# A two-layer transformer stack in float32: three split-weight slots, longer loops, down units of eight blocks, and two up units per row block

## The edit

There are three slots for split weights instead of two, and the loops take 12 units instead of 4. A down unit has 8 blocks instead of 11, so an output tile of 22 blocks ends inside a unit in most cases; its load is cut into pieces, its end is told by a semaphore of its own, and its PSUM tile is one of four instead of two. The down stages are no longer looped. In the two up stages that follow a residual boundary, TensorE takes each row block for units 0 and 1 together.

```diff
-RAW, SPL = 4, 2
+RAW, SPL, LOOP = 4, 3, 12
-PHASES = [("in_a", 19, 8), ("out_a", 8, 8), ("up_a", 44, 8), ("down_a", 16, 11),
+PHASES = [("in_a", 19), ("out_a", 8), ("up_a", 44), ("down_a", 22), ("in_b", 23), ("out_b", 8),
...
+def pieces(name, u):
+    if name[:4] != "down":
+        return [(0, WU, u, 0)]
+    cuts = sorted({WU * u, WU * u + WU} | {c for c in range(0, KD * KF, KH) if WU * u < c < WU * u + WU})
+    return [(a - WU * u, b - WU * u, a // KH, a % KH) for a, b in zip(cuts, cuts[1:])]
...
-            loops = (last - first) // 4
+            loops = (last - first) // LOOP
...
         def peel_of(p):
-            return 8 if p[:4] == "down" else 4
+            return COUNT[p] if p[:4] == "down" else 4
...
-                    act.wait_ge(unit_done, n - SPL + 1 + 4 * i)
-                act.activation(whi[n % SPL][:, 0:cols], raw[n % RAW][:, 0:cols], ACT.Copy).then_inc(hi_done, 1)
+                    act.wait_ge(unit_done, n - SPL + 1 + LOOP * i)
+                act.activation(whi[n % SPL][:, :], raw[n % RAW][:, :], ACT.Copy).then_inc(hi_done, 1)
...
+            def two_units(p, e):
+                for k in range(KD):
+                    operand_ready(p, k)
+                    for u in range(2):
+                        last = block_mm(p, u, k, u, k == 0, k == KD - 1)
+                        if k == KD - 1:
+                            last.then_inc(unit_done, 1)
+                    squares(e, k)
...
-                    pe_.wait_ge(lo_done, n + 1 + 4 * i)
+                    pe_.wait_ge(lo_done, n + 1 + LOOP * i)
                     if up:
-                        m, half = u // 2, u % 2
-                        bank = m % 2
...
-                        if half == 0 and m >= 2:
-                            pe_.wait_ge(evac[p], m - 1 + 2 * i)
-                        for j in range(KH):
-                            r = half * KH + j
-                            last = three(ps[:, bank, :], slot, j, tile(ahi, r), tile(alo, r),
-                                         half == 0 and j == 0, half == 1 and j == KH - 1)
+                        for j in range(WU):
+                            m, r = (WU * u + j) // KF, (WU * u + j) % KF
+                            if r == 0 and m >= 4:
+                                pe_.wait_ge(evac[p], m - 3)
+                            if m == 0 and r == KF - 1:
+                                pe_.wait_ge(hid["alo"], pair_base[up] + KF)
+                            last = three(ps[:, m % 4, :], slot, j, tile(ahi, r), tile(alo, r), r == 0, r == KF - 1)
+                            if r == KF - 1 and j < WU - 1:
+                                last.then_inc(down_done, 1)
...
+                    if p in ("up_b0", "up_b1") and u < 2:
+                        if u == 0:
+                            pe_.wait_ge(lo_done, n + 2)
+                            two_units(p, e)
+                        return
```

More of the change, by code:

```diff
@@ L33 @@
 KF = FF // P
-KH = KF // 2
+WU = 8
 EPS = 1e-6
@@ L45, with raw_loaded @@
 GW = D // NPOOL
-RAW, SPL = 4, 2
-PHASES = [("in_a", 19, 8), ("out_a", 8, 8), ("up_a", 44, 8), ("down_a", 16, 11),
-          ("in_b", 23, 8), ("out_b", 8, 8), ("up_b0", 44, 8), ("down_b0", 16, 11),
-          ("pool", 2, 8), ("up_b1", 44, 8), ("down_b1", 16, 11)]
-FIRST, COUNT, BLOCKS, ORDER = {}, {}, {}, [p[0] for p in PHASES]
+RAW, SPL, LOOP = 4, 3, 12
+PHASES = [("in_a", 19), ("out_a", 8), ("up_a", 44), ("down_a", 22), ("in_b", 23), ("out_b", 8),
+          ("up_b0", 44), ("down_b0", 22), ("pool", 2), ("up_b1", 44), ("down_b1", 22)]
+FIRST, COUNT, ORDER = {}, {}, [p[0] for p in PHASES]
 _n = 0
-for _name, _c, _b in PHASES:
-    FIRST[_name], COUNT[_name], BLOCKS[_name] = _n, _c, _b
+for _name, _c in PHASES:
+    FIRST[_name], COUNT[_name] = _n, _c
     _n += _c
+KH = KF // 2
+def pieces(name, u):
[3 more added lines that the diff above has]
+    return [(a - WU * u, b - WU * u, a // KH, a % KH) for a, b in zip(cuts, cuts[1:])]
+LOADS = [len(pieces(_name, _u)) for _name, _c in PHASES for _u in range(_c)]
+def raw_loaded(n):
+    return 16 * sum(LOADS[n % RAW:n + 1:RAW])
+DOWN_END = {(KF * (m + 1) - 1) // WU: m for m in range(KD)}
+DOWN_INNER = [m for m in range(KD) if KF * (m + 1) % WU]
+DOWN_BASE = {"down_a": 0, "down_b0": len(DOWN_INNER), "down_b1": 2 * len(DOWN_INNER)}
 FLOW = [("norm", 0), ("gemm", "in_a"), ("mix_a", 0), ("gemm", "out_a"), ("norm", 1), ("gemm", "up_a"),
@@ L95, in sem @@
             return ctx.enter_context(nc.semaphore(name))
-        raw = [sb(f"raw{i}", [P, KH * P]) for i in range(RAW)]
-        whi = [sb(f"whi{i}", [P, KH * P], f32r) for i in range(SPL)]
-        wlo = [sb(f"wlo{i}", [P, KH * P], f32r) for i in range(SPL)]
+        raw = [sb(f"raw{i}", [P, WU * P]) for i in range(RAW)]
+        whi = [sb(f"whi{i}", [P, WU * P], f32r) for i in range(SPL)]
+        wlo = [sb(f"wlo{i}", [P, WU * P], f32r) for i in range(SPL)]
         x = sb("x", [P, KD * S])
@@ L197, in build @@
         hi_done, lo_done, unit_done = sem("hi_done"), sem("lo_done"), sem("unit_done")
+        down_done = sem("down_done")
         evac = {p: sem(f"evac_{p}") for p in names}
@@ L239, in build @@
         mix_unit = FIRST["in_b"]
-        def split_cols(n):
-            return next(BLOCKS[p] * P for p in ORDER if FIRST[p] <= n < FIRST[p] + COUNT[p])
         def units(eng, first, last, peel, step):
@@ L249, in units @@
             first = max(first, peel)
-            loops = (last - first) // 4
+            loops = (last - first) // LOOP
             if loops >= 2:
                 with eng.Fori(0, loops) as i:
-                    for u in range(first, first + 4):
+                    for u in range(first, first + LOOP):
                         step(u, i)
-                first += 4 * loops
+                first += LOOP * loops
             for u in range(first, last):
@@ L332, in _, with load @@
             for p in names:
-                n0, cols = FIRST[p], BLOCKS[p] * P
-                def load(u, i, p=p, n0=n0, cols=cols):
+                n0 = FIRST[p]
+                def load(u, i, p=p, n0=n0):
                     n = n0 + u
                     if n >= RAW:
[L339 to L342, removed]
+                        sp.wait_ge(lo_done, n - RAW + 1 + LOOP * i)
+                    for first, end, t, c in pieces(p, u):
+                        sp.dma_start(raw[n % RAW][:, first * P:end * P],
+                                     weights[p][bass.ds(t + LOOP * i, 1), :, c * P:(c + end - first) * P]
+                                     .rearrange("a p c -> (a p) c")).then_inc(raw_ready[n % RAW], 16)
                     if n == 0:
@@ L346, in load @@
                             sp.dma_start(x[:, m * S:m * S + S], xT[:, m * S:m * S + S]).then_inc(ld_x[m], 16)
-                units(sp, 0, COUNT[p], 4, load)
+                units(sp, 0, COUNT[p], peel_of(p), load)
             for m in range(KD):
@@ L439, in _, with split_hi @@
         def _(act):
-            def split_hi(n, i, cols):
-                act.wait_ge(raw_ready[n % RAW], 16 * (n // RAW + 1 + i))
+            def split_hi(n, i):
+                act.wait_ge(raw_ready[n % RAW], raw_loaded(n) + 16 * LOOP // RAW * i)
                 if n >= SPL:
-                    act.wait_ge(unit_done, n - SPL + 1 + 4 * i)
-                act.activation(whi[n % SPL][:, 0:cols], raw[n % RAW][:, 0:cols], ACT.Copy).then_inc(hi_done, 1)
+                    act.wait_ge(unit_done, n - SPL + 1 + LOOP * i)
+                act.activation(whi[n % SPL][:, :], raw[n % RAW][:, :], ACT.Copy).then_inc(hi_done, 1)
             def evacuate(p, u, i):
@@ L455, in evacuate, with normalized @@
                 elif p[:4] == "down":
-                    if u % 2:
-                        act.wait_ge(unit_done, n + 1 + 4 * i)
-                        normalized(p, u // 2, 2 * i, (u // 2) % 2, None)
+                    if u in DOWN_END:
+                        m = DOWN_END[u]
+                        if m in DOWN_INNER:
+                            act.wait_ge(down_done, DOWN_BASE[p] + DOWN_INNER.index(m) + 1)
+                        else:
+                            act.wait_ge(unit_done, n + 1)
+                        normalized(p, m, m % 4, None)
                 elif p[:3] == "out":
                     act.wait_ge(unit_done, n + 1)
-                    normalized(p, u, 0, u % 4, None)
-            def normalized(p, m, i, bank, scale):
+                    normalized(p, u, u % 4, None)
+            def normalized(p, m, bank, scale):
                 if p in XMODE:
-                    act.wait_ge(evac[p], m + 1 + i)
+                    act.wait_ge(evac[p], m + 1)
                 if m >= 2:
-                    act.wait_ge(sq_used, sq_base[p] + m - 1 + i)
-                src = tile(x, m + i) if p in XMODE else ps[:, bank, :]
+                    act.wait_ge(sq_used, sq_base[p] + m - 1)
+                src = tile(x, m) if p in XMODE else ps[:, bank, :]
                 scale = 1.0 if scale is None else scale
```

(99 more changed lines are left out.)

## The program it belongs to

```python
x = x + concat([o_gla, o_swa]) @ w_out              # first block
u = causal_dwconv(rms_norm(x) @ w_up); a, b = split(u)
x = x + (silu(a) * b) @ w_down
for layer in range(2):                              # layer 0: attention mixer, layer 1: pooling mixer
    x = x + rmsnorm(mixer(rmsnorm(x, g[0])), g[1])
    h = rmsnorm(x, g[2])
    x = x + rmsnorm((silu(h @ w_gate) * (h @ w_up)) @ w_down, g[3])
```

## Where the time went without the edit

| | before |
|---|---|
| time, median of 3 runs | 1910.89 us (1888.91 to 1921.81) |
| profiled execution | 1905.15 us, its span 1903.4 us |
| TensorE busy | 1821.3 us, 96% |
| VectorE busy | 832.5 us, 44% |
| ScalarE busy | 686.9 us, 36% |
| TensorE in the chain that ended last | 90% |
| mean granted TensorE clock | 0.956 |
| memory traffic | 142.72 MB, mean 75 GB/s |

### One profiled run, no edit

One profiled execution on the slowest core, in us unless ns is written; L12 is line 12 of the kernel. 1 busy time (PEld: TensorE's weight loads), 2 busy tenths in 40 slices (PEclk: granted clock), 3 DMA queues, 4 the chain that ended last, 5 costly groups with the idle time before them and its releaser, 6 DMA issues.

```text
span 1903.4 us, 22596 instructions
## 1 busy us (share of the span) xinstructions
PE 1821.3 (96%) x8378; PEld 1421.7 (75%) x8378; DVE 832.5 (44%) x1244; ACT 686.9 (36%) x1124; POOL 30.7 (2%) x86
## 2 busy tenths in 40 slices
PE   8899889999999999999998899999998899999996
PEld 6576677888888887766666678888886678888885
DVE  3443256777743333332223454444323644444323
ACT  4533334444432224344333442332222633332221
POOL 1000000000000200000000000000002000000000
PEclk9999799999999998898897999999998899999998
DMA  4111022323322331000000222233322022233221
GB/s 158 56 45 45 23 82 78 106 89 99 116 94 100 104 115 38 13 23 23 12 23 12 89 66 93 94 99 111 107 91 67 22 78 89 98 99 113 96 90 44
DMA packets 37761, 142.72 MB, mean 75 GB/s; under 512 B 4496, under 2 KB 4656, under 8 KB 37440
## 3 DMA queue, kind: packets, MB, share of 16 engines
q1 hardware_dynamic: 36288, 138.43, 22.0%
q0 software_dynamic: 688, 2.31, 0.6%
q10 hardware_dynamic: 720, 1.10, 0.2%
HBM read 139.72 MB, written 2.10 MB: 75 GB/s over the span
## 4 chain that ended last, share of the span: by engine, by line
PE 90%; DVE 5%; ACT 3%; issue 2%; DMA 0%; DVEq 0%; ACTq 0%
PE ps L1301 25%; PE ps L1302 24%; PE ps L1303 24%; PE ps L1590 4%; PE ps L1626 3%; PE ps L1602 2%; DVE x L962 1%; DVE hlo L945 1%; PE ps L1426 1%; ACT hhi L549 1%; PE ps L1533 1%; DVE mt L956 1%; PE ps L1675 1%; PE ps L1391 1%; PE ps L1448 1%
## 5 line engine op out<-in xcount | busy, mean ns | idle before, releaser
L1301 PE MATMUL ps<-hhi,whi 128*128 128x512 f32 x1520 | 621.5, 409 | 41.2 <-DVE hlo L945 23.7
L1302 PE MATMUL ps<-hlo,whi 128*128 128x512 f32 x1520 | 599.5, 394 | 0.0
L1303 PE MATMUL ps<-hhi,wlo 128*128 128x512 f32 x1520 | 599.2, 394 | 0.0
L821 DVE TENSOR_TENSOR wlo<-raw,whi 128x1024 fp32r<-128x1024 f32 (+1 forms) x240 | 313.3, 1306 | 574.5 <-ACT whi L446 572.0
L446 ACT ACTIVATE whi<-raw 128x1024 fp32r<-128x1024 f32 (+1 forms) x240 | 269.3, 1122 | 610.6 <-PE ps L1303 610.1
L1301 PEld LDWEIGHTS ps<-hhi,whi 128*128 128x128 f32 x1520 | 289.9, 191 | 126.4 <-issue 42.5
L1303 PEld LDWEIGHTS ps<-hhi,wlo 128*128 128x128 f32 x1520 | 289.8, 191 | 62.2
L1302 PEld LDWEIGHTS ps<-hlo,whi 128*128 128x128 f32 x1520 | 290.2, 191 | 60.6 <-issue 6.1
L1301 PE MATMUL ps<-ahi,whi 128*128 128x512 f32 x528 | 205.6, 389 | 0.4 <-DVE wlo L821 0.4
L1303 PE MATMUL ps<-ahi,wlo 128*128 128x512 f32 x528 | 205.4, 389 | 0.0
L1302 PE MATMUL ps<-alo,whi 128*128 128x512 f32 x528 | 205.4, 389 | 0.0
(11 more groups left out here) (244 smaller groups left out, 1332.2 us busy)
## 6 DMA issues: line engine op xcount, KB each, us to landing
raw<-w_up_b SPq DMA_DIRECT2D x88, 512.0 KB, 3.5
raw<-w_up_a SPq DMA_DIRECT2D x44, 512.0 KB, 3.5
raw<-w_down_b SPq DMA_DIRECT2D x32, 704.0 KB, 4.0
raw<-w_in_b SPq DMA_DIRECT2D x23, 512.0 KB, 3.5
raw<-w_down_a SPq DMA_DIRECT2D x16, 704.0 KB, 4.0
raw<-w_in_a SPq DMA_DIRECT2D x19, 512.0 KB, 3.5
raw<-w_out_a SPq DMA_DIRECT2D x8, 512.0 KB, 3.5
raw<-w_out_b SPq DMA_DIRECT2D x8, 512.0 KB, 3.4
```

The lines of the kernel that those rows point to most:

```text
L821: dve.tensor_tensor(wlo[n % SPL][:, 0:cols], raw[n % RAW][:, 0:cols], whi[n % SPL][:, 0:cols].bitcast(f32), ALU.subtract).then_inc(lo_done, 1)
L1301: pe_.matmul(out, wh, hi, start=start, stop=False)
L1302: pe_.matmul(out, wh, lo, start=False, stop=False)
L1303: return pe_.matmul(out, wl, hi, start=False, stop=stop)
```

## Forecast, written ahead of the run

The prediction took TensorE to bound the kernel where the change acts. Losing 6.6 us at two boundaries against a gain of 1 to 5 us made about 3 us more: 1914 us, range 1889 to 1930.

## On the chip

The edit cost 0.72% of the run time.

The changed kernel takes 1924.05 us (median of 20 runs, 1905.1 to 1937.64) against 1917.64 us (median of 20) for the kernel before. The ratio is 1.0072, with a 95% interval from 1.004 to 1.0105: slower by 0.7%, some 14 us (0.0072 of 1917.64), inside the 2% but clear of no difference. The ratio is taken from undisturbed runs alone and the medians, 6.4 us (0.33%) apart, from all, so it isn't their quotient. The profiled execution of the changed kernel has a span of 1926.1 us. These are the first lines of its page (engine, busy us, share of the span, instructions).

A forecast was written before the change was run, and what follows sets the result against it.

The forecast's parts named there:

- gain of 1 to 5 us: Starts of stages and fused mixers: a third slot lets a split begin a unit earlier, saving 1 to 5 us.
- The price of the boundaries: Two residual boundaries: TensorE, with unit 1 already done, waits for unit 2; 3.3 us lost at each, 6.6 in all.
- the lower clock behind the idle gap: After TensorE's wait at each boundary: perhaps a little more loss if idling lowers the clock again; no figure given.
- the wait behind the boundary: Behind the last squares: ScalarE's 5.0 us from logarithm to end of wlo, no longer hidden by unit 1's 5.4 us.
- The start of unit 2: First boundary's up stage: unit 2 starts near 1117.4 instead of 1114.1, 3.3 us later; same loss at the second.
- the second block: At the boundary: first of seven full-clock blocks at 2.3 us each, after a first block at the lower level, 4.4 us.
- the steady up loops: First plain FFN's up loop: TensorE busy 235.00 of 235.00 us, so longer loops, third slot and smaller down units save nothing.

## Looking back

### Why the prediction missed

The prediction said 1914 us, about 3 us more than before and no difference that counts. It was built from a loss of 3.3 us at each of two residual boundaries, 6.6 in all, and a gain of 1 to 5 us elsewhere. The time rose by 0.72% (interval 0.40 to 1.05), some 14 us. The range held the time; the forecast that nothing measurable would happen was wrong. Two terms of the sum failed. The price of the boundaries, 6.6 us, was measured at 11.6, above all because the lower clock behind the idle gap (4.6 us) stood at nothing in it; and the gain of 1 to 5 us shows in no whole time.

**The main cause, which the prediction named but priced too low, is the wait behind the boundary.** Two units (weight tiles of 8 blocks) taken together leave TensorE without work when the last square is summed, because unit 2's weights are split only after ScalarE has made rstd, the norm's factor, and loaded a table. TensorE stands idle for 5.16 us at each of the two boundaries, and then runs at the lower clock for a while. From the statistics matmul (it sums the squares ahead of the boundary) to the next down stage the two stretches took 262.3 and 262.2 us against 256.3 and 256.7: 11.6 us of the roughly 14. With only unit 0 taken at the boundary again, and all else as changed, they took 256.2 and 256.8. With the two units added alone to the kernel before, they took 261.4 and 261.8, and the whole kernel was 1.46% slower (0.79 to 2.13), which is more than the 10.3 us of its stretches explain. With unit 2's split moved ahead of the statistics they took 254.8 and 254.0.

**The start of unit 2 was priced rightly on average, in part by luck.** It was forecast 3.3 us later at each boundary. Counted from the statistics matmul, it came 4.2 us later at the first (32.0 against 27.8) and 2.6 us later at the second (30.8 against 28.1), 3.4 on average; the forecast misses each by 0.7 to 0.9 us. One reason is where the clock rose: the second block, put at 2.3 us, took 3.92 us from squares to squares at the first boundary and 2.77 at the second. The reasoning behind the term held: a block for two units takes 2.26 us at full clock (2.3 forecast), more than the time in which a block arrives (the last squares of the kernel before are 2.12 to 2.17 us apart, and TensorE waits 0.3 us ahead of each of these blocks).

**The clock was the term left out of the sum.** The prediction said that the idle stretch would cost "perhaps a little more" if it lowered the clock, and put down nothing for it. Unit 2's first matmuls were 0.43 us apart instead of 0.23. With TensorE kept at work through most of the wait they were 0.23 apart, and the time from unit 2's start to the down stage fell by 1.8 and 2.8 us, to the 228.5 us or so that the kernel before takes. That makes 4.6 us of the 11.6; the later starts, 4.2 and 2.6 us, make nearly all the rest. The kernel before shows the same drop once at each boundary, behind its own idle stretch of 4.6 us, so the price could have been read there. These are its rows at the first.

```profile
1091.97 0.77 PE L1301 MATMUL ps<-hhi,whi 128*128 128x512 f32 x1 [4.58 <-DVE hlo L945]
1092.54 0.63 PE L1302 MATMUL ps<-hlo,whi 128*128 128x512 f32 x1
```

The Trainium skill ("TensorE: Matmul & The Clock Gate", Part 1: The HAM clock gate) calls the throttled state the default one, which activity releases; the traces agree, since the lower pace follows the idle gap and went when the gap was filled.

**The gain of 1 to 5 us from the third slot is not shown.** It was expected at the starts of stages and in the attention mixers. Where the first down stage starts, the change lost instead: TensorE waits 1.90 us instead of 0.41 for unit 1, in every kernel with the 8-block units, three slots and long loops, and 0.41 in those without. That the shorter unit 0, 24 matmuls instead of 33, is what uncovers the same split is read from the timeline and wasn't tried alone. In the attention mixer's stage ScalarE did wait less at its splits (whi, the high part of a weight), but the time moved to its next waits. These are ScalarE's longest waits there (engine, tile, line, releaser: us in total, times, longest), first before, then changed.

```profile
ACT pB L712 <- DVE nmB L1166: 161.9, 88, 11.2
ACT whi L446 <- PE ps L1303: 87.5, 26, 6.5
ACT sq L473 <- PE ps L1303: 6.8, 2, 3.4
```

```profile
ACT pB L738 <- DVE nmB L1195: 191.1, 88, 11.2
ACT whi L468 <- PE ps L1332: 37.3, 9, 4.4
ACT sq L499 <- PE ps L1332: 30.9, 8, 6.1
```

The wait at whi fell by 50.2 us, and those at pB and sq grew by 29.2 and 24.1. What counts is how long TensorE waits for ScalarE there. Before, then changed:

```profile
PE ps L1626 <- ACT pTB L720: 8.3, 12, 2.2
PE ps L1670 <- ACT pTB L746: 6.4, 8, 1.9
```

These waits are 8.3 us in both traces with two slots and 6.4 or 4.5 in the four with three: 1.9 to 3.8 us less, within the forecast gain. The stage's time moved the other way and by more: it took 440.58 us at a granted clock of 0.87 against 432.71 at 0.90. Whether the slot gains or costs anything in the whole time stays open. With one unit at the boundary and the rest of the change in place, the ratio to the kernel before was 1.004 (0.9995 to 1.0085).

**What held:** the forecast that the steady up loops have nothing to give. The changed kernel with one unit at the boundary takes the same time from boundary to down stage as the kernel before, within 0.2 us, with loops of 12 instead of 4. The three losses together, 6.06 + 5.53 + 1.36 us, come to 0.68%, beside the 0.72% measured; the mixers, whose time moves with the clock, are left out of that sum.

### What to carry to other kernels

Work pulled forward into a gap is taken from the place where it stood; look at what it covered there. Here unit 1 was the cover of a 5.0 us chain on another engine, and the pull pays only when that chain is moved as well: with the one split moved ahead, the boundaries became 1.5 and 2.6 us shorter than in the kernel before, instead of 6.1 and 5.5 longer. At the boundaries the third slot gave nothing as long as ScalarE met the split of unit 2 behind the statistics; with the split moved ahead in ScalarE's program, and nothing else changed, the two stretches fell by 15.7 us. When an idle gap on TensorE is priced, add what the pace behind the gap costs, from a gap of like length in the trace at hand.

### What the runs showed of the hardware

One and the same stage took quite different times with the granted clock. Here is the attention mixer's stage, from the statistics matmul ahead of it to the one behind it, as busy time by stretch: the kernel before, then the kernel before with the two units added, which has the same program in this stage.

```profile
653.56:1086.27 432.71, 418.32 (x2184) 298.73 (x2182) 138.97 (x343) 164.10 (x394) 10.03 (x22) 0.90 0.14 44
```

```profile
653.90:1069.78 415.88, 401.48 (x2184) 286.78 (x2182) 138.96 (x343) 163.68 (x394) 10.02 (x22) 0.94 0.15 45
```

The difference is 16.8 us, more than the whole effect under study, at a mean granted clock of 0.90 and 0.94, with the same counts and ScalarE and VectorE busy alike. The changed kernel took 440.58 us there at 0.87. The four kernels with three slots lie between 437.6 and 448.7 us in one profile each. Whether the slots have a part in that, or the clock alone, isn't settled. The whole times go with the clock too: the fastest and the slowest of 23 runs of the kernel before took 1888.65 us at a mean granted clock of 0.965 and 1927.38 at 0.943. This is why the verdicts above rest on the two stretches.
